# Output projections' last blocks: VectorE makes the token sums of a block behind the low part of the next one

## What was changed

The four sums leave `dve_turn` and become a function of their own, `dve_sums`. In stages D and G VectorE's order for the last blocks becomes: low part 4; residual 7, norm 6, low part 5, sums 4; norm 7, low part 6, sums 5; low part 7, sums 6, sums 7. Before, each block's sums stood right behind its own low part. The waits of TensorE and ScalarE are as they were.

```diff
             e.wait_ge(sem("block_H"), since(tag, "block_H", b + 1))
             e.tensor_tensor(hL[:, :, dst], turned(tag, b), f32(hH[:, :, dst]), ALU.subtract)\
                 .then_inc(sem("block_L"), 1)
-            if b < 4 or tag not in "DG":
-                return
-
+
+        def dve_sums(e, tag, b):
             s, blk = sem("token_sums"), slice((b - 4) * P, (b - 3) * P)
             s1, s2, s3, s4 = (t[:, :, blk] for t in (S1, S2, S3, S4))
             x1, x2 = turned(tag, b)[:, 0:4, :], turned(tag, b)[:, 4:8, :]
...
             split_L(e, U0 + 2 * KT + 1)
-            tail(block, lambda b: dve_turn(e, tag, b))
+            for b in range(4):
+                dve_turn(e, tag, b)
+            block(4)
+            for b in range(5, NB):
+                block(b)
+                dve_turn(e, tag, b - 1)
+                if b > 5:
+                    dve_sums(e, tag, b - 2)
+            dve_turn(e, tag, NB - 1)
+            dve_sums(e, tag, NB - 2)
+            dve_sums(e, tag, NB - 1)
```

## The program it belongs to

```python
# first block
    x = x + rms_norm(merged @ w_o[l], norm_mix_post[l])
    h = rms_norm(x, norm_ffn_pre[l])
    f = (jax.nn.silu(h @ w_ffn_gate[l]) * (h @ w_ffn_up[l])) @ w_ffn_down[l]
...
# second block
    h = h + mix @ w_out[layer]
    h = h + conv_ffn(rmsnorm(h, norm_ffn_g[layer]), ...)
```

## Where the time went without the edit

| what | before |
|---|---|
| median of 3 runs | 3230.36 us (3221.41 to 3230.61) |
| profiled execution, its own time | 3227.78 us |
| its span in the trace | 3226.1 us |
| TensorE (PE) busy | 2958.8 us (92%) |
| VectorE (DVE) busy | 1950.7 us (60%) |
| ScalarE (ACT) busy | 1227.0 us (38%) |
| GpSimd (POOL) busy | 605.2 us (19%) |

### Its profile

How to read it: one execution, slowest core, us unless ns; L and a number is a source line. 1 busy time by engine, 2 the same in 40 slices (tenths; PEclk the granted TensorE clock), 3 DMA queues, 4 the chain that set the end, 5 groups by cost and what they waited for, 6 DMA issues and landing times.

```text
span 3226.1 us, 39707 instructions
## 1 busy us (share of the span) xinstructions
PE 2958.8 (92%) x14643; PEld 2396.2 (74%) x14643; DVE 1950.7 (60%) x2600; ACT 1227.0 (38%) x1900; POOL 605.2 (19%) x533
## 2 busy tenths in 40 slices
PE   6889999999979896999999998999988899999997
PEld 5767777777757675888878877788776677777886
DVE  3455565565575537555556674555646777777667
ACT  3441441541532445333221133565734444443112
POOL 2110120210221301222220001333411222221000
PEclk9999999999989898999999999999988999999999
DMA  3231322212222642222223234244234122223233
GB/s 119 85 93 48 88 70 62 85 60 66 87 79 66 222 144 72 78 78 83 91 90 114 92 125 138 87 128 124 104 110 156 53 78 74 73 68 108 101 104 118
DMA packets 227114, 308.09 MB, mean 96 GB/s; under 512 B 12162, under 2 KB 175248, under 8 KB 224416
## 3 DMA queue, kind: packets, MB, share of 16 engines
q1 hardware_dynamic: 207648, 244.93, 23.8%
q0 software_dynamic: 13520, 44.48, 4.1%
q10 hardware_dynamic: 5808, 16.79, 2.0%
HBM read 223.26 MB, written 82.90 MB: 95 GB/s over the span
## 4 chain that ended last, share of the span: by engine, by line
PE 67%; issue 11%; DVE 10%; ACT 5%; DMA 4%; POOL 3%; SPq 0%; ACTq 0%; POOLq 0%; DVEq 0%
PE PS L646 20%; PE PS L359 19%; PE PS L2286 13%; PE PS L1422 2%; PE PS L1388 1%; PE PS L1325 1%; PE PS L1314 1%; PE PS L2889 1%; POOL down_raw L1953 1%; DMA sb_branch<-u_scratch 1%; POOL down_raw L1956 1%; PE PS L2876 1%; POOL down_raw L1951 1%; DVE hL L432 1%; PE PS L1302 1%
## 5 line engine op out<-in xcount | busy, mean ns | idle before, releaser
L646 PE MATMUL PS<-hH,w_H 128*128 128x512 f32 x1072 | 459.2, 428 | 33.0 <-DVE w_L L321 17.0
L646 PE MATMUL PS<-hH,w_L 128*128 128x512 f32 x1072 | 430.7, 402 | 0.0
L646 PE MATMUL PS<-hL,w_H 128*128 128x512 f32 x1072 | 428.8, 400 | 0.0
L2106 DVE TENSOR_TENSOR ffn_sum<-ffn_sum,PS 128x1024 f32<-128x1024 f32 x160 | 195.3, 1220 | 139.4 <-PE PS L359 139.4
L321 DVE TENSOR_TENSOR w_L<-w_raw,w_H 128x1024 fp32r<-128x1024 f32 x107 | 135.0, 1263 | 224.4 <-ACT w_H L316 224.1
L646 PEld LDWEIGHTS PS<-hH,w_H 128*128 128x128 f32 x1072 | 210.2, 196 | 80.6 <-DVE w_L L321 18.9
L2286 PE MATMUL PS<-hH,fast_w 128*128 128x512 f32 x672 | 229.8, 403 | 25.1 <-ACT gate_up L2046 22.8
L646 PEld LDWEIGHTS PS<-hH,w_L 128*128 128x128 f32 x1072 | 207.6, 194 | 47.8
L646 PEld LDWEIGHTS PS<-hL,w_H 128*128 128x128 f32 x1072 | 209.6, 196 | 36.6 <-issue 1.7
L2187 DVE TENSOR_TENSOR gate_up<-PS,gate_up 128x512 f32<-128x512 f32 x210 | 144.1, 686 | 135.9 <-PE PS L2286 130.8
L359 PE MATMUL PS<-hH 128*128 128x512 f32 x960 | 219.8, 390 | 0.0
(11 more groups left out here) (457 smaller groups left out, 6447.8 us busy)
## 6 DMA issues: line engine op xcount, KB each, us to landing
w_raw<-in_w_in SPq DMA_DIRECT2D x62, 512.0 KB, 4.4
u_scratch<-unit_staged SPq DMA_DIRECT2D x50, 512.5 KB, 5.0
w_raw<-in_w_up SPq DMA_DIRECT2D x44, 512.0 KB, 4.1
hidden_scratch<-hidden SPq DMA_DIRECT2D x42, 512.0 KB, 3.8
gate_up<-hidden_scratch SPq DMA_DIRECT2D x20, 1024.0 KB, 4.8
w_raw<-in_w_ffn_gate SPq DMA_DIRECT2D x22, 512.0 KB, 3.9
w_raw<-in_w_ffn_up SPq DMA_DIRECT2D x22, 512.0 KB, 5.2
u_scratch<-unit_staged_f SPq DMA_DIRECT2D x21, 512.0 KB, 4.3
```

The source lines that it names most:

```text
L646: mm = e.matmul(PS[:, f.bank(o, half), :], w[:, k0 + k, :], x[:, k, half * HALF:(half + 1) * HALF], start=(k == 0 and j == 0), stop=(k == ...
L2106: e.tensor_tensor(yacc[:, b, :], yacc[:, b, :], bank2(4 + 2 * (b % 2)), ALU.add).then_inc(added, 1)
```

## Timing with the edit

New time over old: 1.0033, so close to no change.

The changed kernel takes 3237.75 us (median of 14 runs, 3231.26 to 3244.51), the kernel before 3227.34 us in the same measurement (14 runs, 3221.41 to 3231.31). The ratio is 1.0033 with a 95% interval of 1.0025 to 1.0042: by this ratio slower by 10.6 us (8.1 to 13.6).

A forecast was written before the change was run, and what follows sets the result against it. The prediction took VectorE as the chain at both stage ends. Plus 5 us in G and 4.5 in D, a little absorbed by the next stage's start, gave about plus 8.5 us: 3239 us, range 3227 to 3248.

The forecast's parts named there:

- The order of events: Stage D: block 7 turned only after block 5's third sum, low part 7 near 1252.0 instead of 1250.23 us.
- The idle time: VectorE before low part 7 in stage D: stands idle, with two blocks of sums left behind it instead of one.
- GpSimd beside the sums: Last sums beside GpSimd's weight sums: 1.28 us per sum instead of 0.69, about 7 us for two blocks, ending near 1260.2.
- What carries it on: ScalarE's copies start about 5 us later: plus 5 us in G, 4.5 in D, where TensorE had carried the chain.
- The size: Stages D and G: about plus 8.5 us if the next stage's start absorbs a little; slower by over 0.3%: chance 0.45.
- The other side: Copies of the sums have slack, while earlier norms, up to 2.7 us at block 6, carry through: time near 3224 us.

## Review

### Why the prediction was right

The main cause: the change made VectorE, the engine that sets the end of both output projections, stand idle for 4.7 us in stage D and 4.5 us in stage G, because TensorE may turn a block into a pair of PSUM banks only after the sums of the block that lay there, and the new order made those sums late. That made the changed kernel 1.0033 times as long (1.0025 to 1.0042), 10.6 us. With the same order of VectorE's work, but block 6 turned into two banks that were free, so that no turn waited for a late sum, it took 1.0000 times the time before (0.9992 to 1.0009).

- *The order of events.* The forecast, worked out from the durations before, was that the turn of block 7 would wait for the third sum of block 5, low part 7 would start near 1252.0 us and the last sum end near 1260.2. The trace has 1251.95 and 1260.17 (its low part 4 began 0.53 us earlier than in the trace before, so that the distances were forecast half a microsecond too short, and the match of the absolute times is in part luck), and it names the third sum as what releases the turns of blocks 6 and 7.
- *The idle time.* The forecast was that VectorE stands idle there and that two blocks of sums are left behind instead of one. The trace shows gaps of 1.67 and 3.06 us in D, and of 1.39 and 3.07 in G, where before there were none. With the sums of block 5 put before low part 6 and those of block 6 before low part 7, both gaps closed and the time was that of before (1.0001, 0.9989 to 1.0013).
- *GpSimd beside the sums.* The forecast counted about 7 us for two blocks of sums beside GpSimd; they took 7.1 (1253.09 to 1260.17). Of the loss this is the small part: with the waits gone and the two blocks still there, the last sum came only 0.70 us later than before in D. Sums with both inputs in SBUF took 1.05 to 1.28 us there and 0.69 elsewhere, those with one input in PSUM 0.67 to 0.69 in both places. The page "SBUF — State Buffer" of the Trainium skill, section "SBUF: two separate sides", says that a VectorE operation with two SBUF inputs and a GpSimd operation that reads SBUF exclude each other; this trace agrees.
- *What carries it on.* The forecast was plus 5 us through ScalarE's copies of the sums in G and 4.5 in D. At the first later point where TensorE's and ScalarE's paths have met (VectorE's low part of the third group of sums, its distance taken from low part 4), the changed kernel is 5.31 us later in G and 4.87 in D, together 10.18. The estimate for D, that ScalarE had been done just before TensorE, holds: ScalarE had waited 0.67 us for TensorE's products, and of the 5.66 us by which the last sum came later all but 0.8 carried through. With the change in stage D alone the kernel was 3.9 us slower (1.0 to 7.1), so at least a part of D's loss reaches the end.
- *The size.* The sum was given as 8.5 us: 5 and 4.5, less about 1 us taken up by the next stage's start. Nothing shows as taken up: 10.18 us in the two traces, 10.6 measured. The first two terms were 0.3 and 0.4 us too small and of the third nothing was seen, and so the chance of a slowdown over 0.3% was put below one half while 0.33% was measured (the interval reaches down to 0.25%). That the time itself, 3239 us, lay so near 3237.75 is in part luck: it was counted from 3230.36 us, a median of three runs, where fourteen give 3227.34, and this base, 3.0 us too high, made up for a loss about 2 us too small.
- *The other side.* That the copies have slack while earlier norms carry through did not happen. The norm of block 6 did come earlier in D, by 2.65 us against low part 4, but the turn behind it waited for the sums.

One thing stays open. With the sums of block 6 alone put before low part 7, the kernel was 6.8 us slower than before (4.2 to 9.7), while its trace is only 2.68 us later in D and 1.87 in G, together 4.55, at that same later point. The 2.68 us in D are TensorE's: low part 7 was still late, since VectorE stood idle before low part 6 as in the changed kernel, and the 48 products that wait for low part 7 began 2.26 us later, measured from low part 4, and took 13.38 us instead of 12.97 (executions with one and the same order there differ by as much). The 2.2 us between 4.55 and 6.8 lie within the interval and are not explained.

### What to carry to other kernels

Before moving work of the engine that sets the end to a later place, look for who waits for its result: here the moved sums freed PSUM banks, and their reader's place in the order set when the next block could be produced. A buffer that is read late needs another buffer, or other work to fill the wait: either one alone brought the time back here (ratios of 1.0000 and 1.0001, with intervals of about 3 and 4 us either way). Walking the new order forward with the durations of the old trace and the unchanged waits gave the new distances within about half a microsecond.

### What was not expected of the hardware

The 48 products of the next stage that wait for low part 7 ran partly at the lower of TensorE's two clock levels (1.2 GHz), with starts 0.43 us apart, until they came to 0.23 us apart at 2.4 GHz. In stage D they took 12.97 us before (mean granted clock 0.85 between 1251.5 and 1264.5 us), 13.38 with the sums of block 6 before low part 7 (0.83 between 1253.2 and 1266.6), and 13.69 with block 6 in other banks (0.80 between 1247.3 and 1261.0). TensorE had stood idle for about 3 us before each of the first two, and for 5.6 us before the third.

The idle time does not explain these differences. In the changed kernel and in the one with the change in stage D alone, which do the same work in the same order there, TensorE stood idle for 2.86 us (granted clock 0.50 in the stretch before the products of either), and the same 48 products took 12.75 us (0.87 between 1253.2 and 1266.0) and 13.69 (0.80 between 1250.8 and 1264.6). So nearly 1 us at this place differs between executions without any difference in the order, and the 0.4 and 0.7 us of the two runs above cannot be put down to their edits. The forecast had no place for this.
